# Forgetting attention: weights normalised in place on GpSimd and turned by plain transposes, in place of products with diag(1/sum)

**Profile.** One profiled execution on the slowest core, in us unless ns is written; L12 is line 12 of the kernel. 1 busy time (PEld: TensorE's weight loads), 2 busy tenths in 40 slices (PEclk: granted clock), 3 DMA queues, 4 the chain that ended last, 5 costly groups with the idle time before them and its releaser, 6 DMA issues. The chain is left out here.

```text
span 1924.2 us, 27416 instructions
## 1 busy us (share of the span) xinstructions
PE 1713.3 (89%) x10327; PEld 1505.6 (78%) x10333; DVE 848.8 (44%) x1412; ACT 573.1 (30%) x930; POOL 506.5 (26%) x701
## 2 busy tenths in 40 slices
PE   6789988999788877799599599999999997999997
PEld 2557777899566666699478599999999996877776
DVE  1451007650355533445344255555555554354534
ACT  2421113221244432122233233333333332222222
POOL 0431013221000016754123333333333331121111
PEclk6889988999899988888699799999999998999999
DMA  8324531220311059232422211111111112344443
GB/s 311 109 95 148 175 128 47 80 91 26 119 62 37 28 151 219 54 90 71 140 88 82 69 44 44 44 44 44 44 44 44 44 44 77 121 146 161 168 137 131
DMA packets 120994, 182.79 MB, mean 95 GB/s; under 512 B 31292, under 2 KB 89452, under 8 KB 117586
## 3 DMA queue, kind: packets, MB, share of 16 engines
q1 hardware_dynamic: 118450, 172.79, 28.1%
q10 hardware_dynamic: 2464, 8.91, 1.2%
HBM read 150.89 MB, written 30.65 MB: 94 GB/s over the span
## 5 line engine op out<-in xcount | busy, mean ns | idle before, releaser
L2237 PE MATMUL fu_ps<-h_hi,fu_whi 128*128 128x364 f32 (+1 forms) x1056 | 234.0, 330 | 12.4 <-ACT fu_whi L2285 12.4
L2237 PE MATMUL fu_ps<-h_lo,fu_whi 128*128 128x364 f32 (+1 forms) x1056 | 233.4, 329 | 0.0
L2237 PEld LDWEIGHTS fu_ps<-h_hi,fu_whi 128*128 128x128 f32 x1056 | 183.8, 189 | 12.6 <-ACT fu_whi L2285 12.6
L2237 PEld LDWEIGHTS fu_ps<-h_lo,fu_whi 128*128 128x128 f32 x1056 | 183.8, 188 | 0.0
L2242 PE MATMUL fu_ps<-h_hi,fu_wlo 128*128 128x364 f32 (+1 forms) x1056 | 183.1, 329 | 0.0
L2242 PEld LDWEIGHTS fu_ps<-h_hi,fu_wlo 128*128 128x128 f32 x1056 | 176.9, 188 | 0.0
L2458 PE MATMUL fd_ps<-fd_whi,fd_yhi 128*128 128x512 f32 x396 | 124.1, 395 | 21.4 <-DVE fd_wlo L2512 18.1
L2291 ACT ACTIVATE fu_zp<-fu_ps 128x728 f32<-128x728 f32 x44 | 34.3, 779 | 356.1 <-PE fu_ps L2242 356.1
L2255 POOL TENSOR_TENSOR fu_wlo<-fu_w,fu_whi 128x1024 fp32r<-128x1024 f32 x44 | 117.6, 2674 | 86.1 <-ACT fu_whi L2285 86.1
L2483 ACT ACTIVATE fd_whi<-fd_w 128x1024 fp32r<-128x1024 f32 x66 | 69.8, 1060 | 209.7 <-PE fd_ps L2458 184.6
L2458 PE MATMUL fd_ps<-fd_wlo,fd_yhi 128*128 128x512 f32 x396 | 123.7, 394 | 0.0
(11 more groups left out here) (316 smaller groups left out, 3228.1 us busy)
## 6 DMA issues: line engine op xcount, KB each, us to landing
fd_w<-in_w_down SPq DMA_DIRECT2D x66, 512.0 KB, 3.4
wa<-in_w_ada SPq DMA_DIRECT2D x24, 1024.0 KB, 7.8
fu_w<-in_w_up SPq DMA_DIRECT2D x44, 512.0 KB, 3.5
fp_w<-in_w_fm SPq DMA_DIRECT2D x16, 512.0 KB, 3.7
scr_la<-dr_la SPq DMA_DIRECT2D x16, 384.0 KB, 4.0
dr_la<-scr_la SPq DMA_DIRECT2D x16, 384.0 KB, 5.4
scr_qkv<-fp_y SPq DMA_DIRECT2D x9, 544.0 KB, 2.6
dr_stg<-scr_qkv SPq DMA_DIRECT2D x8, 576.0 KB, 6.2
```

The lines of the kernel that those rows point to most:

```text
L2237: pe.matmul(ps[slot][:, n, 0:size], w_hi[:, slot, kk, :], h[:, kk, c:c + size], start=(kk == 0 and h is K.h_hi), stop=False)
```

**Old kernel.**

| | before |
|---|---|
| Time, median of 3 runs | 1924.85 us (1921.22 to 1925.4) |
| Profiled execution: its time, its span | 1926.25 us, 1924.2 us |
| TensorE busy (matmul / weight load) | 1713.3 us (89%) / 1505.6 us |
| VectorE, ScalarE, GpSimd busy | 848.8, 573.1, 506.5 us |
| Attention stage, 505 to 677 us: TensorE, VectorE, ScalarE, GpSimd busy | 146.61, 100.18, 75.29, 7.12 us of 172 |
| Granted TensorE clock in six stretches of that stage | 0.77, 0.99, 0.89, 1.00, 0.95, 0.94 |

**Computes.**

```python
def forgetting_attention(q, k, v, dq, dk, qpos, kpos):
    ...
    def one_block(args):          # 128 queries at a time
        qi, dqi, pi = args
        s = jnp.einsum('bqhd,bkhd->bhqk', qi, k) * scale + jnp.swapaxes(dqi, 1, 2)[..., None] - dk_t[:, :, None, :]
        s = jnp.where(kpos[None, :] <= pi[:, None], s, NEG_INF)
        p = jax.nn.softmax(s, axis=-1)
        return jnp.einsum('bhqk,bkhd->bqhd', p, v)
```

**Patch.** The exponentials are multiplied by 1/sum in place by GpSimd, one instruction per head and unit, and the normalised blocks are turned by TensorE's transpose against the constant identity. VectorE still makes the reciprocal but no longer the diagonal, and the buffer `fa_dg` is gone. GpSimd's copies of the samples' queries are spread over the units. The samples' own attention keeps its diagonal.

```diff
-        dg = sb("fa_dg", [P, 2, 2, P])
...
 @block.gpsimd
-            for b in range(NBATCH):
+
+            def queries(b):
                 t = SEQ + b * SSEQ
                 after(pool, ca_s, b - 1)
                 for h in range(H_C):
                     r = rows_of[h % 2]
                     pool.tensor_copy(qb[r, b % 2, h // 2, h * SSEQ:(h + 1) * SSEQ], K.qkc[r, h // 2, t:t + SSEQ]).then_inc(ca_q, 1)
+
+            def normalise(u, hh):
+                n = (u % NT + 1) * P
+                pool.wait_ge(inv_set, 2 * u + hh + 1)
+                p = pb[:, u % 2, hh, 0:n]
+                pool.tensor_scalar(p, p, st[:, u % 2, hh, 3:4], None, ALU.mult).then_inc(n_set, 1)
+
+            for u in range(UNITS):
+                if u % 3 == 0:
+                    after(pool, n_set, 2 * u)
+                    queries(u // 3)
+                    pool.wait_ge(ca_q, H_C * (u // 3 + 1))
+                normalise(u, 0)
+                normalise(u, 1)
...
 def turn(u):
     for hh in range(2):
-                    pe.wait_ge(dg_set, 2 * u + hh + 1)
+                    pe.wait_ge(n_set, 2 * u + hh + 1)
...
                         for x in range(groups[n][3]):
-                            last = pe.matmul(psT[n % 2][:, x, :], pb[:, u % 2, hh, (b + x) * P:(b + x + 1) * P], dg[:, u % 2, hh, :],
-                                             start=True, stop=True)
+                            last = pe.transpose(psT[n % 2][:, x, :], pb[:, u % 2, hh, (b + x) * P:(b + x + 1) * P], K.ident)
...
 def scale(u, hh):
     dve.wait_ge(p_set, 2 * u + hh + 1)
-                chain.link(dve.reciprocal(st[:, u % 2, hh, 3:4], st[:, u % 2, hh, 2:3]))
-                dve.tensor_scalar(dg[:, u % 2, hh, :], K.ident, st[:, u % 2, hh, 3:4], None, ALU.mult).then_inc(dg_set, 1)
+                dve.reciprocal(st[:, u % 2, hh, 3:4], st[:, u % 2, hh, 2:3]).then_inc(inv_set, 1)
```

More of the change, by code:

```diff
@@ L999, in forgetting_attention @@
         psO = [own.enter_context(nc.psum_tensor(f"fa_psO{i}", [P, 512], F32)) for i in range(2)]
-        c16_set, s_mm, at_chain, max_set, p_set, t_mm, pt_act, pt_dve, pv_mm, dg_set, o_act, o_dve = (
-            sem("fa_" + n) for n in "c16_set s_mm at_chain max_set p_set t_mm pt_act pt_dve pv_mm dg_set o_act o_dve".split())
+        c16_set, s_mm, at_chain, max_set, p_set, t_mm, pt_act, pt_dve, pv_mm, inv_set, n_set, o_act, o_dve = (
+            sem("fa_" + n) for n in "c16_set s_mm at_chain max_set p_set t_mm pt_act pt_dve pv_mm inv_set n_set o_act o_dve".split())
         nb_in = [sem("fa_nb_in0"), sem("fa_nb_in1")]
```

**Estimate beforehand.** The prediction took TensorE's order to set the 172 us attention stage. Turn records worth 18.4 us, less 3 us after the last unit and 2 us elsewhere, gave 13 us off: 1912 us, range 1900 to 1932.

**Outcome.** Run time went up by 0.65%.

The changed kernel takes 1938.82 us (median of 7 runs, 1932.84 to 1940.96) against 1925.4 us (7 runs, 1921.22 to 1929.88): a ratio of 1.0065, with a 95% interval of 1.0045 to 1.0085. It is slower, by 0.65%. Its profiled execution took 1936.52 us, with a span of 1934.7 us.

What follows compares the result with a forecast made beforehand.

Steps and rivals of the forecast that it cites:

- the sum: Attention stage: 18.4 us of turn records that count, less 3 us and 2 us for GpSimd, gives 13 us off.
- the records that go: TensorE's turn: 216 records go at 133 ns, 28.7 us at most; 18.4 us counts, the rest lost waiting for ScalarE.
- rival way: Attention stage: less counted work drops TensorE's clock; stage gains 27 us in length, kernel takes 1939 us; chance 0.2.
- GpSimd's price: GpSimd's multiplication on the path to the turn: 3 us lost after the last unit, 2 us allowed elsewhere.
- upper bound: GpSimd's one-operand multiplication: at most the 1.83 us that its two-operand 128x768 takes.
- hidden, as argued: GpSimd's multiplication before the turn: mostly hidden, as unit 21's diagonal begins at 648.62 and its turn not before 652.09.
- A second reason for the clock: TensorE's turn: the skill says transposes do not raise the clock as matmuls do; no size of its own given.

**Why the prediction was wrong.**

The main cause of the measured outcome: with half the records in the turn, TensorE's granted clock in the attention stage fell from a mean of 0.92 to 0.82, about 39 us more at 1.2 GHz, and TensorE's unchanged matmuls paid for it, 107.7 us busy in place of 92.4, the products with the values most of all (473 ns on average against 388). Four runs show that it was the clock. With the turn made by products again, and all of GpSimd's new work in place, the clock was 0.93 and the time 1.0018 of that before (0.9997 to 1.0040). With the transposes kept and GpSimd's multiplication left out, the clock was 0.76 and the kernel still slower, 1.0039 (1.0020 to 1.0059). With every transpose made twice the clock was 0.92 and the time 0.9991 (0.9971 to 1.0011). With 156 products added where TensorE waits anyway, the clock was 0.89 and the time 0.9974 (0.9956 to 0.9992).

**The step that failed** is the sum, which had no term for the clock. I counted the records that go as time at an unchanged clock (133 ns each, 28.7 us, about 10 of them lost in the wait for ScalarE) and 5 us for GpSimd, 13 us off in all, and put the clock into a rival way with a chance of 0.2. The two profiled executions, over stretches of 182 and 187 us, show each term: the turn's busy time fell by 24.3 us, the wait for ScalarE grew by 9.9, TensorE's other idle time by 4.1, and the matmuls outside the turn took 15.3 us more. The first three come near the sum; the fourth, which the sum put at nothing, turns 10 us off into 5 us on. With products in place of the transposes the matmuls outside the turn were back at 92.6 us. What the profile before had to say for it: the first head's turn ran straight into a wait of 1.66 us for ScalarE, so in large units its saving could only become idle time of TensorE; after the change that wait was 2.22 us.

**The rival way was right in kind, its price was not, and its time was luck.** It put the clock at about 27 us, from the same eight score records at 1.77 and at 3.28 us in the kernel before, spread over half of the scores and values in 12 units. The 15.3 us above are little more than half of that, and those same score records take 1.77 and 3.47 us after the change. That it gave 1939 us, where 1938.8 was measured, is chance: in the profiles the stage is only 4.8 us longer.

**The records themselves were sized nearly rightly.** A transpose is one record of 273 ns at the median, where a product had two of 275, and at the full clock a head of five blocks turns in 0.76 us against 1.33: 114 ns for each record that goes, where I had counted 133. With the clock partly held up (0.89) by the added products, the profiled stage was 177.3 us against 180.6 before, so part of the gain is real once it isn't taken back; the 13 us of the sum were seen in no run.

**GpSimd's price was sized about rightly, its rate was not.** I allowed 5 us on the path. With products and GpSimd's multiplication the kernel took 0.18% more than before, 3.5 us, with an interval that reaches from nothing to 0.4%. But I took a two-operand multiplication (1.83 us for 128x768) as an upper bound, and the one-operand form took 2.20 us. Of GpSimd's 83.2 us most was hidden, as argued: TensorE's weight loads waited 9.5 us for it in the changed kernel and 8.0 with products. How much of the measured loss is GpSimd's stays open.

**A second reason for the clock, named beside the rival way, is not borne out by the runs.** The Trainium skill (TensorE: Matmul & The Clock Gate, Part 4: PE-mode transpose) says that transposes don't count as busy for the clock as matmuls do. Here, among the stage's other products, 432 fp32 transposes held the clock at 0.92, and 432 records of products at 0.93; the measurement decides. The rival way's own reason, less work, was the right one.

What stays open: of the 10.5 us between the two profiled spans only 4.8 lie inside the stage. The rest is in other stages of that one execution, 3.1 us of it before the attention begins, where both kernels are alike and in the profiles of the four experiments the attention begins as early as in the kernel before. How long the stage is in the executions that were not profiled can't be seen, and the profile without GpSimd's work, with 194.5 us, shows that it may be much longer. Why the clock fell further there (0.76), with the same 216 transposes, was not tested. The mean clock of the whole kernel is known for every execution: 0.911 to 0.927 in the changed kernel's seven, 0.925 to 0.944 in 31 of the kernel before; but among executions of one kernel it doesn't order the times (1938.82 us at 0.927, 1932.84 at 0.918).

**What to carry to other kernels.**

Before counting a saving on TensorE, ask whether it lands in a wait: there it is no gain, and, as here, it can lower the granted clock for the work that follows. Read the granted clock by stretches, and look for equal instructions with two durations; they show what the lower clock costs one of them. How many will pay it has to be read from the profile after. If work was removed and the time rose, put as much work back in another form (the same instruction twice, or a product that is overwritten): if the time returns and the clock with it, the lost work was what had held the clock up.

**What the runs showed of the hardware.**

- The clock's response to a small change was large: in the second half of the stage TensorE's busy time fell only from 84.54 us in 100 to 82.77 in 105, but its matmul records fell from 779 to 638 and the clock from 0.97 to 0.81. The lower clock itself stretches the records (the same 16 value products took 3.01 us at a clock of 0.56 and 1.73 at 1.00), so busy time hides how much work there was.
- Fp32 transposes and products of 128x128 ran at nearly the same pace, record for record (273 and 275 ns at the median), and with 432 records of either in the turn the stage was 181.5 us long at a mean clock of 0.92 and 0.93.
- GpSimd's multiplication by a number per partition took longer than the two-operand form of another stage: 2.20 us (f32, in place) against 1.83 us (fp32r written) for 128x768.
